# Expert matrices in transfers of 512 KB, refilled by quarters of a slot

### What is the reference?

```python
def expert_block(args):
    tok, e = args
    xb = x_pad[tok]
    hb = jax.nn.silu(xb @ w_g[e]) * (xb @ w_u[e])   # w_g, w_u: 1024 x 512 for each expert
    return hb @ w_d[e]                               # w_d: 512 x 1024
```

### What does the change do?

Gate and up slots are loaded in four transfers of 512 KB, each a row of 4 KB for each partition. In the steady loop a quarter of gate and of up is refilled as soon as TensorE has read that quarter: `gate_up` now signals after k = 1, 3 and 5, and at the end. The semaphores for landed data stay two per slot pair, for halves, and count 64 for each expert instead of 32. Down matrices and everything else stay.

```diff
+            def load_quarter(w, l, e, s, part, landed):
+
+                a = part * (SLOT // 4)
+                sp.dma_start(ring[:, s, a:a + SLOT // 4], w[l][:, bass.ds(e, 1), a:a + SLOT // 4]).then_inc(landed, 16)
+
+            def load_quarters(w, l, e, s, landed):
+                for part in range(4):
+                    load_quarter(w, l, e, s, part, landed[part // 2])
+
...
-                    load_whole(w_gate, l, n, g, ld_gu[u])
+                    load_quarters(w_gate, l, n, g, ld_gu[u])
...
-                    load_whole(w_up, l, n, up, ld_gu[u])
+                    load_quarters(w_up, l, n, up, ld_gu[u])
...
                 for n in range(LAG, NE):
                     u = n % LAG
                     g, up = slots(l, u)
-                    for half, freed in enumerate((gu_half[l], ES[l]["gu_done"])):
-                        sp.wait_ge(freed, n - LAG + 1)
-                        load_part(w_gate, l, n, g, half, ld_gu[u][half])
-                        load_part(w_up, l, n, up, half, ld_gu[u][half])
+                    for part in range(4):
+                        if part < 3:
+                            sp.wait_ge(gu_part[l], 3 * (n - LAG) + part + 1)
+                        else:
+                            sp.wait_ge(ES[l]["gu_done"], n - LAG + 1)
+                        load_quarter(w_gate, l, n, g, part, ld_gu[u][part // 2])
+                        load_quarter(w_up, l, n, up, part, ld_gu[u][part // 2])
...
-                    if half_read and k == 3:
-                        last.then_inc(half_read, 1)
+                    if part_read and k in (1, 3, 5):
+                        last.then_inc(part_read, 1)
...
-                    gate_up(S, n, xT[q % 2][:, :, j * CAP:(j + 1) * CAP], (g, up), ld_gu[u], turns * 32, gu_half[l])
+                    gate_up(S, n, xT[q % 2][:, :, j * CAP:(j + 1) * CAP], (g, up), ld_gu[u], turns * 64, gu_part[l])
```

More of the change, by code:

```diff
@@ L207, in build @@
         ld_gu = [[sem(f"ld_gu{u}_{half}") for half in range(2)] for u in range(LAG)]
-        gu_half = [sem(f"gu_half{l}") for l in range(LAYERS)]
+        gu_part = [sem(f"gu_part{l}") for l in range(LAYERS)]
         ld_down = [sem(f"ld_down{v}") for v in range(DLAG)]
@@ L360, in over @@
                     for half in range(2):
-                        sp.wait_ge(ld_gu[u][half], turns * 32)
+                        sp.wait_ge(ld_gu[u][half], turns * 64)
                     sp.wait_ge(ld_down[n % DLAG], down_turns(l, n))
@@ L530, in gather, with gate_up @@
                 last.then_inc(S["gather_done"], 1)
-            def gate_up(S, n, x, at, landed=None, count=None, half_read=None):
+            def gate_up(S, n, x, at, landed=None, count=None, part_read=None):
                 before(pe, S["hid_ready"], n, 1)
```

### Where does the old version spend its time?

The page is one execution under the profiler, slowest core; times in us unless marked ns, Lnnn a source line. Parts: engine busy times, 40 slices in busy tenths (PEclk is TensorE's granted clock), DMA queues, the critical chain, the costliest instruction groups (busy, mean ns, idle before and its releaser), DMA issues.

```text
span 1165.9 us, 20662 instructions
## 1 busy us (share of the span) xinstructions
PE 887.6 (76%) x9324; PEld 541.5 (46%) x9324; DVE 201.7 (17%) x505; ACT 147.0 (13%) x348; POOL 65.0 (6%) x44
## 2 busy tenths in 40 slices
PE   9899998666677666665799999977666667666675
PEld 6566575333344333333378856644343333433333
DVE  7955321000000000000032224100000000000000
ACT  4344211000000000000020002100000000000001
POOL 5970000000000000000000000000000000000000
PEclk9999999888777988888899999988888887898979
DMA  9338889999999999999999514999999999999996
GB/s 352 129 146 327 337 356 422 422 423 423 423 423 421 422 424 422 422 422 423 420 425 421 233 72 190 422 422 424 424 422 423 424 420 421 423 424 422 423 421 284
DMA packets 57422, 440.07 MB, mean 377 GB/s; under 512 B 6512, under 2 KB 8560, under 8 KB 15472
## 3 DMA queue, kind: packets, MB, share of 16 engines
q1 hardware_dynamic: 57328, 438.67, 90.8%
HBM read 437.60 MB, written 1.05 MB: 376 GB/s over the span
## 4 chain that ended last, share of the span: by engine, by line
SPq 58%; PE 26%; DMA 9%; DVE 3%; issue 2%; DVEq 1%; ACT 1%; ACTq 0%
SPq L318 47%; SPq L325 10%; DMA ring<-in_w_expert_up 8%; PE psum L882 7%; PE psum L544 3%; PE psum L483 2%; PE psum L668 2%; PE psum L576 2%; PE psum L528 1%; PE psum L850 1%; PE psum L899 1%; PE psum L564 1%; PE psum L716 1%; PE psum L470 1%; PE psum L498 1%
## 5 line engine op out<-in xcount | busy, mean ns | idle before, releaser
L544 PE MATMUL psum<-ring,keep 128*32 128x256 f32 x4096 | 325.6, 474 | 248.3 <-issue 126.5
L544 PEld LDWEIGHTS psum<-ring,keep 128*32 128x32 f32 x4096 | 156.5, 130 | 403.7 <-issue 206.3
L1060 DVE TENSOR_TENSOR stage<-stage,psum 128x128 f32<-128x128 f32 x64 | 18.4, 288 | 755.9 <-ACT stage L1423 755.9
L576 PE MATMUL psum<-ring,keep 128*32 128x256 f32 x1504 | 91.1, 382 | 1.3 <-ACT keep L1428 1.3
L1423 ACT ACTIVATE stage<-psum 128x128 f32<-128x128 f32 x64 | 17.7, 277 | 561.5 <-PE psum L544 561.5
L882 PE MATMUL psum<-keep,ring 128*128 128x256 f32 x384 | 83.3, 379 | 0.4 <-DVE keep L1121 0.4
L564 PE MATMUL psum<-stage,keep 32*128 32x256 f32 x1024 | 77.3, 418 | 1.0 <-ACT stage L1434 1.0
L882 PEld LDWEIGHTS psum<-keep,ring 128*128 128x128 f32 x384 | 72.8, 190 | 10.4 <-issue 0.6
L528 PEld LDWEIGHTS psum<-keep 128*128 128x128 f32 x512 | 64.5, 205 | 16.3 <-issue 16.2
L528 PE MATMUL psum<-keep 128*128 128x128 f32 x512 | 69.9, 294 | 0.0
L576 PEld LDWEIGHTS psum<-ring,keep 128*32 128x32 f32 x1504 | 44.5, 109 | 40.4 <-issue 16.4
(11 more groups left out here) (221 smaller groups left out, 586.2 us busy)
## 6 DMA issues: line engine op xcount, KB each, us to landing
ring<-in_w_expert_gate SPq DMA_DIRECT2D x128, 1024.0 KB, 30.4
ring<-in_w_expert_up SPq DMA_DIRECT2D x128, 1024.0 KB, 31.5
ring<-in_w_expert_down SPq DMA_DIRECT2D x46, 2048.0 KB, 32.1
stage<-in_w_expert_down SPq DMA_DIRECT2D x14, 2048.0 KB, 31.9
ring<-in_w_in_conv SPq DMA_DIRECT2D x6, 2048.0 KB, 27.6
ring<-in_w_in_even SPq DMA_DIRECT2D x2, 2048.0 KB, 13.3
ring<-in_w_out_even SPq DMA_DIRECT2D x2, 2048.0 KB, 10.3
stage<-in_w_expert_down SPq DMA_DIRECT2D x8, 512.0 KB, 23.8
```

The lines of the kernel that those rows point to most:

```text
L544: last = pe.matmul(bank[0][c * CAP:(c + 1) * CAP, 0:256], x[:, k, :], both[:, k, :, c * P:(c + 1) * P], start=(k == 0), stop=(k == KD - 1))
L576: last = pe.matmul(bank[3][c * CAP:(c + 1) * CAP, 0:256], turned[b][:, f * CAP:(f + 1) * CAP], (first if first is not None and f < 2 else ...
```

### How long did it take before?

| | before |
|---|---|
| time, median of 3 | 1168.09 us |
| the profiled execution: its time, its span | 1167.65 us, 1165.9 us |
| TensorE matmuls busy | 887.6 us (76%) |
| moved by DMA | 440.07 MB, mean 377 GB/s |
| gate transfers, up transfers | 128 and 128, of 1024 KB |
| down transfers of 2048 KB | 60 |
| chain that ended last | DMA queue's issues (SPq) 58%, TensorE 26%, DMA 9% |
| of that, the issue of gate and up transfers (L318) | 47% |

### What happened to the run time?

The kernel now needs 1.6% more time.

| | before | after |
|---|---|---|
| time, median | 1168.38 us (4 runs, 1168.03 to 1171.43) | 1187.11 us (4 runs, 1186.3 to 1188.0) |
| ratio | | 1.0155, 95% interval 1.0136 to 1.0174 |
| the profiled execution: its time, its span | 1167.65 us, 1165.9 us | 1188.0 us, 1186.2 us |
| moved by DMA | 440.07 MB, mean 377 GB/s | 440.11 MB, mean 371 GB/s |
| DMA packets | 57422 | 94288 |

A forecast was written before the change was run, and what follows sets the result against it. The prediction took the kernel as bound by what the DMA engines move from each layer's third expert refill on. 1168.1 + 4 (4 KB rows) - 1 (earlier first refill) = 1171 us, between 1164 and 1188.

The forecast's parts named there:

- the expert stages are bound by DMA: From each layer's third expert refill to its end, DMA engines hold 422 GB/s while TensorE works 236 of 350 us.
- 4 KB rows lower the rate: Gate and up transfers: halving rows from 8 KB lowers 422 GB/s towards 417; 4 us added in the sum.
- the full effect at 7.6 us: Gate and up matrices, 268 MB: 636 us at 422 GB/s, 644 at 417, so up to 7.6 us more.
- about half of it, 4 us: Row cost entered in the sum, since the 417 GB/s stretches are 3 us short and other matrices keep their rows.
- the finer refill gains at the start of a layer: Queue dry at layer start: first refill 0.9 us earlier in both layers, 1 us gained on the path, at most 2.
- The rival that every transfer costs 2.13 us to issue: Over 58 refills, nine transfers take 19.5 us where bytes need 14.9; kernel near 1430 us; one chance in ten.
- an issue into a full queue takes at least 2.13 us: Read from the timeline before, for 1 MB and 2 MB; held for back pressure, with 0.33 us when the queue has room.

### Why was the prediction right in direction and too small in size?

The main cause is the row length. The kernel is bound by what the DMA engines move in the two expert stages, and each row costs its engine about 8 ns besides its bytes. With the gate and up rows halved to 4 KB, and nothing else of the transfers changed, the kernel took 1184.9 us against 1168.4: 16.5 of the 18.7 us that were lost. With rows of 2 KB it took 1220.5 us: three times the added rows, 3.2 times the loss in the whole time and 3.0 times in the expert stages (49.5 against 16.4 us). With twice the transfers but rows still of 8 KB, each transfer over every second partition, it took 1169.8 us against 1169.5. The recorded packets name the place: a DMA engine was busy with a row of 8 KB for 313 ns and with two of 4 KB for 324 (medians).

Point by point:

- That the expert stages are bound by DMA, so that a change of the rate goes straight into the time, was right: 422 GB/s became 415, and the two stages took 8.0 and 9.2 us more.
- That 4 KB rows lower the rate was right; its size is the step that failed. The prediction put the full effect at 7.6 us, from the 417 GB/s of the output projection's matrices, whose rows are of 4 KB, in two windows of 3 us, and then took about half of it, 4 us. Of the two reasons given, that the other matrices keep their rows was already in the 7.6, which counts gate and up alone, and that the windows are short says nothing on which way they err. Alone the rows cost 16.5 us. The next 3 us of the same transfers moved 408 GB/s, and all 9 us together 414; the prediction left that window out. With 414 its own sum would have given 12.3 us. An expert's 6.29 MB take 15.16 us at the measured 415; take off 4.97 us for the down matrix at 422, and gate and up moved at 412 GB/s. For 268 MB that is 652 us instead of 636, which is the 16 us. Between 100 and 130 us, with rows of 8 KB and 16 KB, the rate in windows of 5 us swings between 413 and 446 in the kernel before, so windows of 3 us could not carry a difference of 1 to 2%.
- That the finer refill gains at the start of a layer was right, and its size somewhat small: 1 us was forecast, at most 2. The first refill came 0.87 us sooner after the first matmul in layer 0, and with the quarters' refill undone in the changed kernel the time rose from 1187.1 to 1189.2 us, the expert stages by 1.0 and 1.2 us.
- The rival that every transfer costs 2.13 us to issue, 1430 us in all, was rightly set aside: in the changed kernel a full queue took most 512 KB transfers in 1.05 to 1.08 us, and the DMA engines stayed as busy as before (share 1.02 against 1.01), so the issues did not hold them up. That an issue into a full queue takes at least 2.13 us was read too strictly: the trace before has 2 MB transfers at 2.10 to 2.12 us there, and single ones of 1 MB at 0.78.
- Not foreseen: with 4 KB rows, twice the transfers cost 4.3 us (1189.2 against 1184.9 us, both refilled by halves), while with 8 KB rows they cost nothing measurable. In the expert stages 3.0 us of the 4.3 show; 2.0 of those lie where the drained queue fills again: there the kernel with 512 KB transfers moved 318 and 303 GB/s in the two layers, and the one with 1 MB transfers 392 in both. Where the other 1.0 us arises, and the reason, are open.

So 16.5 us for rows, 4.3 for more transfers of short rows, less 2.1 for the finer refill, make the 18.7 us. The expert stages of the profiled executions say the same: 16.4 and 3.0, less 2.2, are the 17.2 us that the two stages took longer.

The measured time lies near the top of the forecast range of 1164 to 1188 us, away from its likeliest value of 1171. That the range held it was luck: with the full 7.6 us the sum reaches 1175, and nothing in the forecast leads to the 1188 at which the range ends.

How the Trainium skill reads here: its page "DMA: Bandwidth & Descriptors", section "Measured (HBM→SBUF, 128 partitions, SWDGE, issued from GpSimd)", advises batches of at least 1 MiB for 75% of peak. The runs here differ for a stream that is always queued: transfers of 512 KB held 422 GB/s when their rows stayed at 8 KB. The same page, section "Why small descriptors are slow (HBM only)", describes a fixed overhead for each packet, and calls it worth while to join consecutive descriptors only at 256 B and below. A fixed cost for each row agrees with the 8.1 and 8.5 ns measured here. No run here joined descriptors, but the fixed cost told far above 256 B: rows of 4 KB in place of 8 KB cost 16.5 us.

### What carries over to other kernels?

Where a stage is bound by DMA, count rows before bytes or transfers: number of rows for each engine, times 8 ns here, is the price of cutting them. If a finer refill is wanted, cut a transfer so that its rows keep their length, and let every piece reach over the whole range of partitions, as the alternate ones did here. A rate that decides by 1 or 2% is read from a window of hundreds of us, or at least from every window of the transfer, not from the best of them.

### What did the runs show of the hardware that was not expected?

- Transfers that cover 64 neighbouring partitions moved 242 GB/s between 180 and 400 us where 64 alternate ones moved 422, and the kernel took 1916 instead of 1170 us, with as many transfers and rows. The DMA engines were all busy (share 1.01), and the median row of 8 KB took 569 ns instead of 312. The Trainium skill, page "DMA: Bandwidth & Descriptors", section "The descriptor swizzle", gives partitions 0 to 63 to one half of the 16 ports and 64 to 127 to the other; a rate of 0.57 agrees with that. That the ports are the cause is argued, not measured.
- A full queue holds less when its rows are shorter. With 1 MB transfers the median time from issue to landing of a gate transfer was 30.4 us for rows of 8 KB, 20.4 for 4 KB and 16.4 for 2 KB. With transfers of 512 KB and rows of 8 KB over alternate partitions it was 24.0 us.
- Each added transfer brings 16 packets of 4 B, as many as there are DMA engines, of 9 ns each (median); 4,096 of them cost nothing measurable (ratio 1.0004, 0.9993 to 1.0015).
- TensorE's granted clock can stand at its lower level just before the experts of layer 0 in one execution and not in another: 0.50 (1.2 GHz) between 144 and 148 us in the kernel of alternate partitions and in the changed one, 0.91 in the one before; over 145 to 155 us it was 0.69, 0.66 and 1.00. The first expert then started at 155.05 and 155.28 us instead of 151.98.
